# Twelve chunks of a modulation product moved from TensorE to VectorE, among the attention steps

## The diff under test

Twelve of the 48 chunks, three quads of the second layer, are computed by VectorE. In attention step s it multiplies the chunk that belonged to step s - 1 with the silu vector, one scalar for each partition, and adds it into a row of 1024 on all 128 partitions (`mod_sum`); TensorE later adds the partitions of a finished quad and turns them by 8 small matmuls with ones (`mod_turn_sum`). Only the vector for `c` is computed so. Numbering, waits and copies of the other chunks follow, and some tiles of the attention are packed closer to make room.

```diff
 BUBBLE_MODS = list(range(44, 48))
+VECTOR_BEATS = [0, 1, 2, 3, 6, 7, 8, 9, 12, 13, 14, 15]
+VECTOR_MODS = [FIRST + 2 * _s for _s in VECTOR_BEATS]
+TENSOR_MODS = [_j for _j in range(48) if _j not in VECTOR_MODS]
+TENSOR_QUADS = list(range(8)) + [11]
+VECTOR_QUADS = [8, 9, 10]
+VECTOR_TURNS = {5: 8, 11: 9, 17: 10}
+LAST_TURN = 7
 
 
...
+def tensor_mods(s, first):
+
+    return [j for j in (beat_mods(s)[:1] if first else beat_mods(s)[1:]) if j not in VECTOR_MODS]
+
+
+def vector_mods(s):
+
+    return [j for j in beat_mods(s) if j in VECTOR_MODS]
+
+
+def vector_turns(s):
+
+    return [VECTOR_TURNS[s]] if s in VECTOR_TURNS else []
+
+
+def mod_rank(j):
+
+    return TENSOR_MODS.index(j)
+
+
+def mod_part(j):
+
+    if j in VECTOR_MODS:
+        n = VECTOR_MODS.index(j)
+        return VECTOR_QUADS[n // MOD_PARTS], n % MOD_PARTS
+    return TENSOR_QUADS[mod_rank(j) // MOD_PARTS], mod_rank(j) % MOD_PARTS
+
+
 def turned_after(j):
...
@@ -376,9 +415,10 @@
         gate = view(big, 4096, 16, T)
         vtok = view(big, 8192, 2, 1024)
         logit = view(more, 12288, 3, PACK)
-        prob = view(more, 14848, 3, PACK)
-        expo = view(more, 16384, 3, PACK)
-        soft = [rstd[:, c, 0:PACK] for c in range(2)] + [view(more, 17920, PACK)]
+        prob = view(more, 14592, 3, PACK)
+        expo = view(more, 15744, 3, PACK)
+        soft = [rstd[:, c, 0:PACK] for c in range(2)] + [view(more, 16896, PACK)]
+        mod_sum = view(more, 17280, D)
         prob_t = [std[:, c, 0:PACK] for c in range(2)]
         o_t = nlat
         small = view(big, 10240, 16, 8)
...
+                        pool.wait_ge(s_mod_used, mod_rank(j - 2) + 1)
+                elif j >= 3 and j - 3 in VECTOR_MODS:
+                    pool.wait_ge(s_mod_added, VECTOR_MODS.index(j - 3) + 1)
                 elif j >= 3:
-                    pool.wait_ge(s_mod_used, j - 2)
-                quad, part = j // MOD_PARTS, j % MOD_PARTS
-                mv = w["mod_w_2"][j // MODS].rearrange("(k p) n -> p k n", p=P)
+                    pool.wait_ge(s_mod_used, mod_rank(j - 3) + 1)
+                quad, part = mod_part(j)
+                mv = w["mod_w_2"][quad // (MOD_QUADS // 2)].rearrange("(k p) n -> p k n", p=P)
                 at = D * (quad % (MOD_QUADS // 2))
                 src = mv[:, 2 * part:2 * part + 2, at:at + D]
...
@@ -1070,6 +1111,16 @@
                                               buffer[:, k, 512 * half:512 * half + 512],
                                               start=(part == 0), stop=(part == MOD_PARTS - 1))
                 mm.then_inc(s_mod_used, 1)
+
+            def mod_turn_sum(quad):
+
+                pe.wait_ge(s_mod_added, MOD_PARTS * (VECTOR_QUADS.index(quad) + 1))
+                wait_free(pe, "mod_turn", quad)
+                b = bank_of("mod_turn", quad)
+                for m in range(8):
+                    mm = nc.tensor.matmul(bank[b][:, 2 * m:2 * m + 2], mod_sum[:, m * P:(m + 1) * P], ones[:, 0:2],
+                                          start=True, stop=True)
+                mm.then_inc(full[b], 1)
 
             def mod_turn(quad):
 
...
@@ -1167,8 +1218,10 @@
                         qkv_chunk(c)
                     else:
                         product_split(stage, 0, c)
-                for j in beat_mods(s)[1:]:
+                for j in tensor_mods(s, False):
                     mods(j)
+                for quad in vector_turns(s):
+                    mod_turn_sum(quad)
                 if s >= 4 and s % 2 == 0:
                     g = (s - 4) // 2
                     kind = 2 * g // HEADS
...
@@ -1754,12 +1807,12 @@
 
             def mod_rows(j):
 
-                quad = j // MOD_PARTS
-                if j % MOD_PARTS == MOD_PARTS - 1:
-                    act.wait_ge(s_mod_used, j + 1)
-                    if quad >= 2:
-                        wait_full(act, "mod_turn", quad - 2)
-                    nc.scalar.activation(mrow[:, quad % 2, :], sbank[3], ACT.Copy).then_inc(s_mod_left, 1)
+                rank = mod_rank(j) // MOD_PARTS
+                if mod_rank(j) % MOD_PARTS == MOD_PARTS - 1:
+                    act.wait_ge(s_mod_used, mod_rank(j) + 1)
+                    if rank >= 2:
+                        wait_full(act, "mod_turn", TENSOR_QUADS[rank - 2])
+                    nc.scalar.activation(mrow[:, rank % 2, :], sbank[3], ACT.Copy).then_inc(s_mod_left, 1)
                 for quad in turned_after(j):
                     leave_modulation(quad)
 
...
@@ -2316,6 +2371,21 @@
                     settle(last)
                     tt(logit[:, c], logit[:, c], expo[:, c], ALU.subtract).then_inc(s_arg, 1)
 
+            def add_modulation(j):
+
+                quad, part = mod_part(j)
+                v.wait_ge(m_landed[j % 3], 16 * (j // 3 + 1))
+                if part == 0 and quad > VECTOR_QUADS[0]:
+                    wait_full(v, "mod_turn", quad - 1)
+                for k in range(2):
+                    rows, by = mod_w[j % 3][:, k, :], cvec[:, 2 * part + k, 0:1]
+                    if part == k == 0:
+                        settle(nc.vector.tensor_scalar(mod_sum, rows, by, None, ALU.mult))
+                    else:
+                        settle(nc.vector.scalar_tensor_tensor(mod_sum, rows, by, mod_sum, ALU.mult, ALU.add))
+                v.sem_inc(s_mod_added, 1)
+
+            v.wait_ge(s_cvec, 3)
             for s in range(HALVES + 1):
                 if s < HALVES:
                     front(s)
@@ -2323,6 +2393,8 @@
                     back(s - 1)
                 if s in BEAT and BEAT[s] + 3 < 20:
                     low("qkv", BEAT[s] + 3)
+                for j in vector_mods(s - 1) if s >= 1 else []:
+                    add_modulation(j)
 
 
```

More of the change, by code:

```diff
@@ L72, in beat_mods @@
     return [j for j in (FIRST - 1 + 2 * s, FIRST + 2 * s) if j < LATE_MODS[0]]
+def tensor_mods(s, first):
[11 more added lines that the diff above has]
+    return TENSOR_QUADS[mod_rank(j) // MOD_PARTS], mod_rank(j) % MOD_PARTS
 def turned_after(j):
-    return [(j - 5) // MOD_PARTS] if j >= 5 and j % MOD_PARTS == 1 else []
+    if j in VECTOR_MODS:
+        return []
+    n = mod_rank(j)
+    return [(n - 5) // MOD_PARTS] if n >= 5 and n % MOD_PARTS == 1 else []
 def mod_turns(j):
@@ L94 @@
         EARLY += mod_turns(_j)
+    EARLY += [("mod_turn", _q) for _q in vector_turns(_s)]
     if _s >= 4 and _s % 2 == 0:
@@ L173 @@
 PLACE |= {x: GROUP["mixes"] + n for n, x in enumerate(MIXES)} | {x: GROUP["conv_outs"] + n for n, x in enumerate(CONV_OUTS)}
-PLACE["mod_turn", MOD_QUADS - 2] = GROUP["mod_turn"]
+PLACE["mod_turn", LAST_TURN] = GROUP["mod_turn"]
 PLACE |= {("up_ctx", s): GROUP["up_rest"] + s - UP_FIRST for s in range(UP_FIRST, 22)}
@@ L509, in program @@
         s_mod_used = sem("modulation_weights_used")
+        s_mod_added = sem("modulation_rows_added_by_vector")
         s_mod_left = sem("modulation_rows_copied")
@@ L795, in _ @@
                 if late:
-                    for m in LATE_MODS:
-                        if m < j and LATE_BUFFER[m] == LATE_BUFFER[j]:
-                            last = m
                     if j >= LATE_MODS[2]:
-                        pool.wait_ge(s_mod_used, last + 1)
+                        pool.wait_ge(s_mod_used, mod_rank(j - 2) + 1)
+                elif j >= 3 and j - 3 in VECTOR_MODS:
+                    pool.wait_ge(s_mod_added, VECTOR_MODS.index(j - 3) + 1)
                 elif j >= 3:
-                    pool.wait_ge(s_mod_used, j - 2)
-                quad, part = j // MOD_PARTS, j % MOD_PARTS
-                mv = w["mod_w_2"][j // MODS].rearrange("(k p) n -> p k n", p=P)
+                    pool.wait_ge(s_mod_used, mod_rank(j - 3) + 1)
+                quad, part = mod_part(j)
+                mv = w["mod_w_2"][quad // (MOD_QUADS // 2)].rearrange("(k p) n -> p k n", p=P)
                 at = D * (quad % (MOD_QUADS // 2))
@@ L1006, in ffn_split @@
                 if n == 0:
-                    pe.wait_ge(s_mod_left, MOD_QUADS)
+                    pe.wait_ge(s_mod_left, len(TENSOR_QUADS))
                     for m in range(4):
                         mm = nc.tensor.matmul(sbank[0][:, 0:16].rearrange("p (h m s) -> p m h s", h=2, m=4)[:, m],
-                                              mrow[:, (MOD_QUADS - 1) % 2, m * P:(m + 1) * P], sum_halves, start=True, stop=True)
+                                              mrow[:, (len(TENSOR_QUADS) - 1) % 2, m * P:(m + 1) * P], sum_halves, start=True, stop=True)
                     mm.then_inc(s_last_turn, 1)
@@ L1052, in mod_chunk @@
             def mod_chunk(j):
-                quad, part = j // MOD_PARTS, j % MOD_PARTS
+                _, part = mod_part(j)
+                rank = mod_rank(j) // MOD_PARTS
                 if j >= BUBBLE_MODS[0]:
@@ L1063, in mod_chunk @@
                     pe.wait_ge(m_landed[j % 3], 16 * (j // 3 + 1))
-                if part == 0 and quad:
-                    pe.wait_ge(s_mod_left, quad)
+                if part == 0 and rank:
```

(13 more changed lines are left out.)

## The program it belongs to

```python
# first layer: two kinds of attention, 8 heads each, causal
proj = xn @ w_in[l]
q_a, k_a, v_a, q_b, k_b, v_b, gate_a, gate_b = jnp.split(proj, split_at, axis=-1)
y_a = moba_attention(q_a, k_a, v_a) @ w_out_moba      # softmax with a slope by distance
y_b = stick_breaking_attention(q_b, k_b, v_b) @ w_out_sb
...
# second stack, for each of its 2 layers
def modulate(h, shift, scale):
    return h * (1.0 + scale) + shift
# six vectors of 1024 (shift, scale, gate; for the mixer and for the ffn) from
# c (1024 numbers) for the latent tokens and c_ctx for the context tokens:
#   silu(c) @ mod_w[layer] + mod_b[layer],  mod_w: 2 x 1024 x 6144, float32 (50 MB)
```

## Where the time went without the edit

| | before |
|---|---|
| median of three runs | 1846.36 us (1841.34 to 1850.29) |
| the profiled execution's own time | 1847.99 us |
| its span | 1846.2 us |
| mean granted TensorE clock | 0.972 |
| TensorE matmul busy | 1708.6 us (93%) |
| VectorE busy | 1132.2 us (61%) |
| ScalarE busy | 579.5 us (31%) |
| read from HBM | 513.53 MB, 279 GB/s over the span |

### One profiled run, no edit

How to read it: one execution, slowest core, us unless ns; L and a number is a source line. 1 busy time by engine, 2 the same in 40 slices (tenths; PEclk the granted TensorE clock), 3 DMA queues, 4 the chain that set the end, 5 groups by cost and what they waited for, 6 DMA issues and landing times.

```text
span 1846.2 us, 24761 instructions
## 1 busy us (share of the span) xinstructions
PE 1708.6 (93%) x9774; PEld 1321.0 (72%) x9774; DVE 1132.2 (61%) x2078; ACT 579.5 (31%) x918; POOL 584.9 (32%) x570
## 2 busy tenths in 40 slices
PE   6999999998879888799869888999999999999999
PEld 6876688876537356567536656989999745589997
DVE  4334357877687787767787667575553326635554
ACT  4444433211121212111211113443333445634332
POOL 0111100777657676557767761000000100000000
PEclk9998999999999999899989989999999999999999
DMA  7998875999999999999999995845555323035553
GB/s 274 317 324 286 285 267 187 409 409 409 409 401 390 409 409 408 398 362 408 408 409 409 409 401 183 279 145 183 182 182 163 95 67 102 1 114 183 182 183 136
DMA packets 223420, 515.93 MB, mean 279 GB/s; under 512 B 13324, under 2 KB 122204, under 8 KB 223324
## 3 DMA queue, kind: packets, MB, share of 16 engines
q0 software_dynamic: 86784, 318.80, 44.5%
q1 hardware_dynamic: 136192, 195.71, 31.0%
q10 hardware_dynamic: 348, 0.11, 0.0%
HBM read 513.53 MB, written 1.05 MB: 279 GB/s over the span
## 4 chain that ended last, share of the span: by engine, by line
PE 59%; DMA 22%; DVE 9%; POOL 5%; issue 3%; ACT 2%; SPq 0%; DVEq 0%; POOLq 0%
DMA more<-in_peer_v_dram,idx 12%; PE bank L920 9%; PE bank L923 9%; PE bank L921 9%; DMA more<-in_peer_u_dram,idx 6%; POOL more L814 5%; PE bank L1282 4%; PE wide L1334 4%; PE wide L1069 2%; DVE more L2503 2%; DMA weights<-in_w_in_dram 2%; PE bank L874 1%; PE wide L1607 1%; PE bank L1561 1%; PE bank L995 1%
## 5 line engine op out<-in xcount | busy, mean ns | idle before, releaser
L2112 DVE TENSOR_TENSOR low_weights<-weights,high_weights 128x2048 fp32r<-128x2048 f32 x107 | 245.1, 2292 | 314.3 <-ACT high_weights L1716 314.0
L2503 DVE CUSTOM_DVE_ANT_0 more<-more,wide 128x1024 f32<-128x1024 f32 x256 | 310.8, 1219 | 152.9 <-DMA more<-in_peer_u_dram,idx 150.7
L920 PE MATMUL bank<-high_input,high_weights 128*128 128x256 f32 x1264 | 360.7, 285 | 7.1 <-DVE low_input L2112 7.0
L921 PE MATMUL bank<-high_input,low_weights 128*128 128x256 f32 x1296 | 364.6, 281 | 0.0
L923 PE MATMUL bank<-low_input,high_weights 128*128 128x256 f32 x1264 | 357.3, 283 | 0.0
L814 POOL DMA_INDIRECT more<-in_peer_u_dram,idx x256 | 285.4, 1115 | 198.1 <-DVE dots L2503 88.9
L1334 PE MATMUL wide<-more,rstd 128*128 128x512 f32 x476 | 243.0, 646 | 78.0 <-ACT rstd L1904 60.5
L1716 ACT ACTIVATE high_weights<-weights 128x2048 fp32r<-128x2048 f32 x107 | 204.7, 1914 | 304.2 <-DMA weights<-in_ffn_w_gate_dram 78.8
L814 POOL DMA_INDIRECT more<-in_peer_v_dram,idx x256 | 253.7, 991 | 115.3 <-issue 68.7
L920 PEld LDWEIGHTS bank<-high_input,high_weights 128*128 128x128 f32 x1264 | 239.4, 189 | 16.7 <-issue 16.3
L921 PEld LDWEIGHTS bank<-high_input,low_weights 128*128 128x128 f32 x1296 | 249.0, 192 | 0.5 <-issue 0.5
(11 more groups left out here) (296 smaller groups left out, 2313.7 us busy)
## 6 DMA issues: line engine op xcount, KB each, us to landing
weights<-in_ffn_w_down_dram SPq DMA_DIRECT2D x33, 1024.0 KB, 4.9
weights<-in_ffn_w_gate_dram SPq DMA_DIRECT2D x30, 1024.0 KB, 5.5
weights<-in_ffn_w_up_dram SPq DMA_DIRECT2D x30, 1024.0 KB, 5.4
weights<-in_conv_w_in_dram SPq DMA_DIRECT2D x24, 1024.0 KB, 9.2
weights<-in_w_in_dram SPq DMA_DIRECT2D x20, 1024.0 KB, 9.9
nrm<-in_mod_w_dram POOLq DMA_DIRECT2D x14, 1024.0 KB, 8.7
sq<-in_mod_w_dram POOLq DMA_DIRECT2D x13, 1024.0 KB, 7.2
h_ctx<-in_mod_w_dram POOLq DMA_DIRECT2D x13, 1024.0 KB, 6.8
```

Source lines behind the costliest of these rows:

```text
L920: first = nc.tensor.matmul(out, cut(high), hi, start=start, stop=False, **more_args)
L921: nc.tensor.matmul(out, cut(w_lo[b]), hi, start=False, stop=False, **more_args)
L2112: return nc.vector.tensor_tensor(out, a, b, op)
L2503: nc.vector.tensor_tensor_reduce(u, u, wide[0][:, :], 1.0, 0.0, ALU.mult, ALU.add, dots[:, n % 16:n % 16 + 1]).then_inc(s_dot, 1)
```

## A guess before measuring

TensorE was taken to set the pace of the attention steps, with late buffer returns stalling it. Losses of 90, 25 and 15 us less 10 gave 120, taken as 107 for overlap: 1953 us, range 1905 to 2000.

## Measured

The kernel now needs 6.3% more time.

The changed kernel took 1965.48 us (median of 4 runs, 1963.16 to 1968.19) against 1845.74 us before (median of 4), a ratio of 1.0632 with an interval of 1.061 to 1.0655: 120 us slower. The profiled execution had a span of 1966.4 us.

A forecast was written before the change was run, and what follows sets the result against it.

The forecast's parts named there:

- The circle: Attention steps: VectorE returns a buffer late, behind low half, high half and projection; 21.8 us where a step takes 9.
- The count of the steps: Attention steps with additions in 1 to 4, 7, 8, 10: 12.8 us lost in each of seven, 90 us.
- The other additions: Five additions in attention steps with no low half ahead of them: some 5 us each, 25 us.
- The overlap of neighbouring circles: Attention steps: evictions and transfers may run during the wait, so 107 us is taken in place of 120.
- The clock: TensorE's granted clock falls in idle stretches, to 0.50 after a thin stretch: 15 us allowed.
- The 13 less 3 us that TensorE would keep: Twelve modulation chunks taken from TensorE save 12.8 us, three longer turns give back some 3; 10 us taken off.
- the way to 1837 us: Strongest opposing case: VectorE's additions come early enough, buffers return in time, TensorE keeps its saving; about 1837 us; faster 0.06.
- It has the idle time, so the amount isn't the trouble: VectorE in the attention steps: two passes per chunk, about 2.6 us, fit its idle time; the place is the trouble.

## Looking back

### Why the prediction was right, and what it had wrong

**The main cause of the 120 us is the late return of the modulation buffers.** TensorE used to free a buffer an attention step ahead of the step that needs the next chunk in it. After the change VectorE frees it, from a place in its queue that it reaches only when the same step's projection has ended and both halves of new weights are made. With this one wait replaced by one for the landed transfer, and all the vector work left in its place on other data, the kernel took 1865.38 us in place of 1965.48 us: 100 of the 120 us came back. With the work taken away and the wait left, it took 1930.87 us (one run), still 83 us slower than before. With the addition moved one step ahead, and nothing else, it took 1886.88 us; with its place exchanged with the low half of the weights in the same step 1905.42 us (one run); and with both 1862.87 us.

**The circle: right, with two terms off that partly cancel.** The forecast was that each such step would close a circle of 21.8 us where 9 had been enough: evictions 2.3, high half 1.92, low half 2.29, addition 2.6, issue and landing 5.9, a modulation chunk 1.07 and a projection 5.7. The profile shows the circle link by link: high half at 108.15 us, low half at 110.09, addition at 112.30, transfer at 115.26, TensorE's chunk at 120.94, and steps of 23.3 to 28.2 us for steps 2 to 5. Issue and landing took 5.7 us there. The evictions were put too high: 0.9 us. TensorE's part was put too low: its chunk took 1.93 us, and the projection behind it 7.2 us, because the granted clock was 0.50 (1.2 GHz) for the first 5 us after the wait. This step took 23.3 us.

**The count of the steps: right.** Seven steps were to lose 12.8 us each, 90 us, before the clock was counted; the seven (2 to 5, 8, 9, 11) lost 103 us with it. The other additions were put at 25 us; 15 us came behind step 14 and 7 us in steps 10 and 14.

**The overlap of neighbouring circles: wrong.** The terms were added up to 120 us, and 13 us were taken off because evictions and transfers of one circle might run during the wait of the next. The whole 120 us came. With this deduction the forecast was 12 us too low; that the sum without it fits within a microsecond is partly luck, since the clock was put too low and the evictions and the saving of TensorE too high.

**The clock: right in kind.** It was put at 15 us on top. In the profile the granted clock was 0.77 in the mean from 60 to 375 us, against 0.97 before from 60 to 256 us. No run separates its cost from the waits. An estimate from the same stretches, read microsecond by microsecond: TensorE was busy at the lower level for about 62 us, before for 10 us, and half of the difference is time lost, 26 us. In the same way it is 44 us, and 17 us lost, in the kernel with free buffers and all vector work, and 37 us, and 14 us lost, in the one with free buffers and none: nearly all of what the first of them still loses, and more than the second does. The page "TensorE: Matmul & The Clock Gate" of the Trainium skill, section "HAM oscillation — how this bites in real kernels", describes this pattern: bursts of matmuls between waits for transfers, each burst beginning at the throttled rate. By that description a long wait costs a second time, in the burst behind it, and the trace agrees: 0.50 in the last 5 us of a wait that ended at 98.15 us and in the 5 us behind it, then 1.00. All nine waits of 6 us or more in that profile ended at the lower level.

**The 13 less 3 us that TensorE would keep: wrong, and with it the way to 1837 us.** The forecast subtracted 10 us for the chunks that TensorE no longer does, and held that a kernel with punctual buffers would keep them. With the buffers free and the vector work taken away besides, the kernel took 1853.04 us, 0.3 to 0.8% slower than before. TensorE did make the first three steps 1 to 2 us shorter each. Where the gain went is open, with two readings that the profile of this kernel offers and no run separates:

- The transfers. A step brings in about 3 MB, and the transfers were busy 0.87 of the time from 60 to 256 us before, and 0.9 to 1.0 in most steps. They reached 1.04 after three faster steps; then ScalarE waited 3.8 us for weights, held up the copy of a finished quad, TensorE waited 3.6 us for that, and the clock fell for 7 us.
- The new turns. The 8 matmuls that add and turn a quad of VectorE's are recorded as 16 of 2 columns and took 1.95 us; the turn of a quad before is recorded as 8 of 4 columns and took 1.05 us. Behind each of the three such groups the granted clock fell to 0.50 within 2 to 4 us of its start, for 24 us in all, though TensorE waited for nothing longer than 0.6 us there. That is some 11 us lost, an estimate (half of the 23 us that TensorE was busy at that level), as much as the twelve chunks gave.

**"It has the idle time, so the amount isn't the trouble": only mostly true.** VectorE was busy for half of the time in these steps, and yet its 29 us of passes cost 12 us when they held no buffer (1865.38 against 1853.04 us). An addition at the end of a step of its queue stands ahead of the next step's first half of the softmax, and the row of sums that TensorE turns is ready only behind it: TensorE waited up to 2.8 us for probabilities and 3.3 us for the sums, 9 us in four waits, against 0.2 us without the passes. The size of a pass was right: 1.28 us with a second tensor, 0.75 us for the plain multiplication. The page "VectorE: DVE Perf Modes" of the Trainium skill, section "The perf-mode tier table", puts float32 `tensor_tensor` at the single rate and `tensor_scalar` at twice that; the trace agrees (2.29 us for 2048 elements on two tensors, 0.75 us for 1024 on one), and the pass with two tensors and a scalar, for which the table has no row, lies near the single rate.

So the 120 us divide into 100 for the return of the buffers with all that it brings about, 12 for the passes in their place, and 7 for the rest, whose cause is open. The parts are differences of medians in this order of removal; in another order they could come out otherwise. They were measured on different chips, on which the kernel before took 1843.63 to 1847.90 us, so each is uncertain by a few microseconds.

### What to carry to other kernels

When work moves to another engine, look first at what that engine's instruction releases, and follow its queue back: what stands ahead of the release, what that waits for, and how many steps lie between the release and the next use of the buffer. An engine that is idle half of the time can be the worst place for a release if its queue waits for the end of the same step. And where a matmul engine and the transfers both run near full, don't count on keeping what is taken from one of them: here 10 us of saved TensorE work came to nothing. Look at the granted clock stretch by stretch before and after, behind new groups of tiny matmuls too, and not only at the waits.

### What the runs showed of the hardware that I had not expected

The granted clock fell where TensorE hadn't waited. In the kernel with free buffers and no vector work, TensorE's longest waits for others from 60 to 256 us are these, and yet it was granted 0.90 of the clock over that stretch, against 0.97 before:

```profile
PE wide L1110 <- ACT rows_m L1815: 3.6, 1, 3.6
PE wide L1110 <- DMA sq<-in_mod_w_dram: 3.3, 2, 2.0
```

```profile
60.00:261.00 201.00, 192.80 (x1299) 151.53 (x1298) 81.56 (x124) 80.46 (x134) 25.02 (x35) 0.90 0.82 293
```

By the difference of 0.07 over 201 us, some 28 us more than before lay at the half level (0.07 x 201 / 0.5), an estimate from the two means; up to half of that is time lost. There were five falls. One, at 92 us, lies in the wait of 3.6 us. One, at 160 us, the kernel before has too, at the same place and as long (10 us). The other three begin 2 to 4 us after the start of a turn of VectorE's sums (L1121, 8 matmuls recorded as 16 of 2 columns). The first of them, with the stretches around it:

```profile
123.03 1.95 PE L1121 MATMUL bank<-consts,more 128*128 128x2 f32 x16
```

```profile
120.00:123.00 3.00, 3.00 (x26) 2.05 (x25) 1.72 (x7) 1.57 (x5) 0.00 (x0) 1.00 1.02 383
123.00:126.00 3.00, 3.00 (x27) 2.61 (x23) 0.00 (x0) 0.79 (x3) 0.71 (x1) 1.00 0.67 194
126.00:133.00 7.00, 7.00 (x32) 5.20 (x32) 3.99 (x7) 2.85 (x6) 1.43 (x2) 0.51 0.72 249
```

TensorE is busy in all three stretches. The seven kernels with such turns have 21 of them: behind 15 the granted clock fell within 5 us of their start, one lay at the lower level already, and behind five nothing fell (two of them in the changed kernel itself, at 182.7 and 282.7 us). Behind the turns of the kernel before, recorded as 8 matmuls of 4 columns, it fell in none of ten cases between 60 and 300 us. A link between the new turns and the falls is likely from these counts, but not shown: no run leaves only the turns out.
